# Transposing and splitting by token tile, moving the embedding product behind the mixer, and projecting the values first

**Profile.** How to read it: one execution, slowest core, us unless ns; L and a number is a source line. 1 busy time by engine, 2 the same in 40 slices (tenths; PEclk the granted TensorE clock), 3 DMA queues, 4 the chain that set the end, 5 groups by cost and what they waited for, 6 DMA issues and landing times. The chain is left out here.

```text
span 2485.9 us, 30329 instructions
## 1 busy us (share of the span) xinstructions
PE 2264.9 (91%) x12760; PEld 1910.3 (77%) x12760; DVE 1348.0 (54%) x1786; ACT 1122.9 (45%) x1571; POOL 136.7 (6%) x246
## 2 busy tenths in 40 slices
PE   5669999998878999979998998999988999989998
PEld 1247878777657998869987977997878997968986
DVE  4464353544354555566456675555555555565554
ACT  4245352332654444345344464443354443454442
POOL 1010000000200000000002000000300000000000
PEclk7788999999899999989999999999999999979999
DMA  8753353443223555515555503555534555525552
GB/s 306 170 170 102 119 182 123 152 155 117 96 68 98 190 186 178 181 42 185 189 179 178 173 18 114 186 189 171 164 103 123 187 186 169 188 69 157 186 187 102
DMA packets 222995, 375.18 MB, mean 151 GB/s; under 512 B 6963, under 2 KB 145499, under 8 KB 222731
## 3 DMA queue, kind: packets, MB, share of 16 engines
q1 hardware_dynamic: 216970, 354.56, 43.8%
q0 software_dynamic: 5888, 18.67, 2.8%
HBM read 370.03 MB, written 3.15 MB: 150 GB/s over the span
## 5 line engine op out<-in xcount | busy, mean ns | idle before, releaser
L1698 DVE TENSOR_TENSOR raw_split<-raw,hi 128x2048 fp32r<-128x2048 f32 x337 | 766.6, 2290 | 509.6 <-ACT hi L1185 509.4
L1185 ACT ACTIVATE hi<-raw 128x2048 fp32r<-128x2048 f32 x337 | 638.1, 1910 | 444.1 <-PE psum L463 308.3
L463 PE MATMUL psum<-hcols_split,hi 128*128 128x256 f32 (+1 forms) x4128 | 816.9, 298 | 6.4 <-DVE hcols_split L1748 3.4
L463 PEld LDWEIGHTS psum<-hcols_split,hi 128*128 128x128 f32 x4128 | 665.5, 193 | 32.8 <-issue 7.9
L463 PE MATMUL psum<-hcols_split,raw_split 128*128 128x256 f32 (+1 forms) x2064 | 612.5, 297 | 0.0
L463 PE MATMUL psum<-hi,work_split 128*128 128x512 f32 x1856 | 575.0, 389 | 0.0
L463 PEld LDWEIGHTS psum<-hcols_split,raw_split 128*128 128x128 f32 x2064 | 398.3, 193 | 9.6
L463 PEld LDWEIGHTS psum<-hi,work_split 128*128 128x128 f32 x1856 | 348.4, 188 | 72.2
L463 PE MATMUL psum<-raw_split,work_split 128*128 128x512 f32 x928 | 361.1, 389 | 0.0
L463 PE MATMUL psum<-hi,hcols_split 128*128 128x512 f32 (+1 forms) x1024 | 315.8, 389 | 19.7 <-DVE hcols_split L2076 12.0
L463 PEld LDWEIGHTS psum<-hi,hcols_split 128*128 128x128 f32 x1024 | 195.7, 196 | 61.3 <-issue 17.2
(11 more groups left out here) (294 smaller groups left out, 1554.9 us busy)
## 6 DMA issues: line engine op xcount, KB each, us to landing
raw<-in_mlp_w SPq DMA_DIRECT2D x128, 1024.0 KB, 5.4
raw<-in_w_ada SPq DMA_DIRECT2D x48, 1024.0 KB, 5.3
raw<-in_w_mlp_in SPq DMA_DIRECT2D x32, 1024.0 KB, 5.6
raw<-in_w_mlp_out SPq DMA_DIRECT2D x32, 1024.0 KB, 5.0
raw<-in_da_w_in SPq DMA_DIRECT2D x24, 1024.0 KB, 5.2
raw<-in_ple_gate_w SPq DMA_DIRECT2D x16, 1024.0 KB, 5.0
raw<-in_fox_w_in SPq DMA_DIRECT2D x12, 1024.0 KB, 5.3
raw<-in_nsa_w_in SPq DMA_DIRECT2D x10, 1024.0 KB, 5.3
```

The source lines that it names most:

```text
L463: return e.matmul(out_, lhs, rhs, start=start, stop=stop, skip_group_check=True)
L1185: act(hi[c % HI_SLOTS][:, :], raw[c % RAW_SLOTS][:, :], ACT.Copy).then_inc(*mark("chunk_hi", c))
L1698: e.tensor_tensor(twin(r), r, h.bitcast(F32), subtract).then_inc(*mark("chunk_lo", c))
```

**Starting point.**

| what | value |
|---|---|
| median of 3 runs | 2490.16 us (2487.61 to 2490.41) |
| profiled execution, its span | 2487.66 us, 2485.9 us |
| mean granted TensorE clock | 0.949 |
| TensorE busy (matmul) | 2264.9 us, 91% |
| VectorE, ScalarE busy | 1348.0 us (54%), 1122.9 us (45%) |
| TensorE waits for x (line 1719, before a transpose) | 27.4 us, 13 times, longest 2.7 |

**Computes.**

```python
for i in range(DEPTH_2):
    g = norm_g[i]
    h = rmsnorm(x, g[0])
    y = diff_attention(h, ...) or nsa_attention(h, ...) or forgetting_attention(h, ...)
    x = x + rmsnorm(y, g[1])
    y = jnp.square(jax.nn.relu(rmsnorm(x, g[2]) @ mlp_w1[i])) @ mlp_w2[i]
    x = x + rmsnorm(y, g[3])
    x = x + jax.nn.sigmoid(x @ ple_gate_w[i]) * (p[i] @ ple_w[i])
```

**Modification.** Transposes and splits of x go tile by tile (`turn_tile`), on all engines. The gate product and the value products begin with tile 0 and call the transposes of tile 1 in between; both take their first two chunks together. The product of `p` moves from behind the MLP to between mixer and MLP, with the take of its weight chunk on all three engines; its result is copied from PSUM to SBUF (`ple_y`), and `p` is loaded after the last scores and transposed within the output product. The values are projected before queries and keys in the differential and forgetting mixers; in the sparse mixer one of the two value projections goes first, and its other small products are put in another order (not shown, nor the hunks of the forgetting mixer).

```diff
         if i % 3 == 0:
+            plan_half_k(A["da_w_in_2"][i // 3], 2 * D, 3 * D)
             plan_stationary(A["da_w_in_2"][i // 3], 0, 2 * D)
-            plan_half_k(A["da_w_in_2"][i // 3], 2 * D, 3 * D)
...
+        def turn_tile(key, x_key, first_bank, t):
+            for k in range(KT):
+                bk = first_bank + k // 2
+                w.wait_ge(*at("x", x_key, t, k // 4))
+                if k % 2 == 0:
+                    bank_wait(bk)
+                step = e.transpose(bank(bk)[:, (2 * (k % 2) + t) * P:(2 * (k % 2) + t + 1) * P], x_rows[:, t, k * P:(k + 1) * P], ident[:, :])
+                if k % 2:
+                    step.then_inc(*mark("cols_turned", key, t, k // 2))
+                    freed[bk] = ("cols", key, t, k // 2)
...
+            if second_tile:
+                groups[:2] = [[0, 1]]
             for group in groups:
                 chunks = [take() for _ in group]
                 start, stop = begin and group[0] == 0, end and group[-1] == n_chunks - 1
...
                                 for m, (lhs, rhs) in enumerate(three([c[:, first_k + 2 * n + j, t * P:(t + 1) * P] for c in cols],
...
                         ticks.also(("chunk_used", n), ("y", key, 1, 1))
                 else:
-                    step.then_inc(*mark("chunk_used", chunks[0][0]))
...
-        def wide_values(i, cols_key, signal, after=None):
+        def wide_values(i, cols_key, signal, second_tile):
             for ch in range(2):
...
+                chunks = [take(), take()]
+                for t in range(TT):
+                    bk = 2 * ch + t
+                    bank_wait(bk)
+                    for k_half, (_, parts) in enumerate(chunks):
                         for j in range(4):
-                            w.wait_ge(*at("cols", cols_key, 2 * k_half + j // 2))
+                            w.wait_ge(*at("cols", cols_key, t, 2 * k_half + j // 2))
...
+                        if ch == 0 and t == 0 and k_half == 0:
+                            second_tile()
+                    step.then_inc(*mark("v_product", i, ch, t))
+                    freed[bk] = (signal, i, ch, t)
...
+                    ticks.also(("chunk_used", c), ("v_product", i, ch, 1))
+
+        def turn_p(i, bk):
+            w.wait_ge(*at("at_p", i))
...
+                    step = e.transpose(bank(bk)[:, (2 * k + t) * P:(2 * k + t + 1) * P], p_rows[:, t, k * P:(k + 1) * P], ident[:, :])
...
+        def differential(i, a, cols_key, second_tile):
+            wide_values(i, cols_key, "da_v", second_tile)
             for n in range(8):
                 columns_product(i, "qk_cols", (i, n), cols_key, n)
-            wide_values(i, cols_key, "da_v")
 
...
-            turn_cols(f"mix{i}", X_BEFORE[i], 4)
+            turn_tile(f"mix{i}", X_BEFORE[i], 4, 0)
+            second_tile = lambda: turn_tile(f"mix{i}", X_BEFORE[i], 4, 1)
...
+            turn_tile(f"mlp{i + 2}", f"mix{i}", 4 - y_first, 0)
+            _, parts = take()
             for t in range(TT):
                 for ch in range(2):
-                    freed[4 + 2 * t + ch] = ("ple_mixed", i, t, ch)
-            turn_cols(f"ple{i}", f"mlp{i + 2}", 0)
-            rows_product((slim_h, slim_l), KT, f"gate{i}", lambda n: ("cols", f"ple{i}", n))
+                    bk = y_first + 2 * t + ch
+                    w.wait_ge(*at("ple_lo", i))
+                    bank_wait(bk)
+                    for j in range(2):
+                        for m, (lhs, rhs) in enumerate(three([c[:, j, t * P:(t + 1) * P] for c in p_split], [half(c[:, j, :], ch) for c in parts])):
+                            step = mm(bank(bk), lhs, rhs, j == 0 and m == 0, j == 1 and m == 2)
+                    step.then_inc(*mark("ple_product", i, t, ch))
+                    freed[bk] = ("ple_y", i, t, ch)
+                    if t == 1 and ch == 0:
+                        turn_tile(f"mlp{i + 2}", f"mix{i}", 4 - y_first, 1)
+            ticks.also(("chunk_used", chunk[0] - 1), ("ple_product", i, 1, 1))
+            mlp(f"mlp{i + 2}", f"mlp{i + 2}")
+
+            turn_tile(f"ple{i}", f"mlp{i + 2}", 4, 0)
+            rows_product((slim_h, slim_l), KT, f"gate{i}", lambda n, t: ("cols", f"ple{i}", t, n), second_tile=lambda: turn_tile(f"ple{i}", f"mlp{i + 2}", 4, 1))
...
+        def turn_tile(key, gain, first_bank, t, *ready):
             for r in ready:
                 w.wait_ge(*at(*r))
+            ts = slice(t * P, (t + 1) * P)
             for b in range(KT // 2):
-                w.wait_ge(*at("cols_turned", key, b))
-                src = bank(first_bank + b).rearrange("p (k n) -> p k n", k=2)
+                src = bank(first_bank + b).rearrange("p (k n) -> p k n", k=2)[:, :, ts]
+                w.wait_ge(*at("cols_turned", key, t, b))
                 if gain is None:
...
+                    act(slim_h[:, 2 * b:2 * b + 2, ts], src, ACT.Copy).then_inc(*mark("cols_hi", key, t, b))
...
+                        step = act(slim_h[:, k, ts], src[:, j, :], ACT.Identity, scale=gain[:, k:k + 1])
+                    step.then_inc(*mark("cols_hi", key, t, b))
...
-            turn_cols(f"mlp{i + 2}", column(f"n2_{i}"), 4 - y_first, ("y", f"mix{i}", 1, 1))
+            take()
+            for t in range(TT):
+                turn_tile(f"mlp{i + 2}", column(f"n2_{i}"), 4 - y_first, t, ("y", f"mix{i}", 1, 1))
+                for ch in range(2):
+                    w.wait_ge(*at("ple_product", i, t, ch))
+                    act(half(ple_y[:, t, :], ch), bank(y_first + 2 * t + ch), ACT.Copy).then_inc(*mark("ple_y", i, t, ch))
...
-            mlp(f"mlp{i + 2}", ("x", f"mix{i}", 1, 1), turn_p)
-            rows_product(1)
+            mlp(f"mlp{i + 2}", ("x", f"mix{i}", 1, 1))
             for t in range(TT):
                 tail_squares(f"mlp{i + 2}", t, y_banks(t), lambda ch: ("y", f"mlp{i + 2}", t, ch))
-            turn_cols(f"ple{i}", None, 0, ("y", f"mlp{i + 2}", 1, 1))
+            for t in range(TT):
+                turn_tile(f"ple{i}", None, 4, t, ("y", f"mlp{i + 2}", 1, 1))
             rows_product(KT // 2)
...
+            if i < 3:
+                for t in range(TT):
+                    turn_tile(f"mix{i + 1}", column(f"n0_{i + 1}"), 4, t, ("y", f"gate{i}", 1, 1))
...
+        def tail(key, i, x, y, gain, junk, x_before, gain_ready, between=None):
             for ch in range(2):
                 w.wait_ge(*at("tail_square", key, i, ch))
                 w.wait_ge(*at(*gain_ready))
                 e.tensor_tensor(half(junk, ch), half(y, ch), half(gain, ch), mult).then_inc(*mark("tail_gain", key, i, ch))
+            if between:
+                between()
             for ch in range(2):
...
+                     lambda ch: ("x", x_key, t, ch), gain_ready, between if t == 1 else None)
...
+        def turn_tile(key, gain, first_bank, t, bs=range(KT // 2)):
+            ts = slice(t * P, (t + 1) * P)
+            for b in bs:
...
-                        step = e.scalar_tensor_tensor(slim_l[:, k, :], src[:, j, :], gain[:, k:k + 1], slim_h[:, k, :].bitcast(F32), mult, subtract)
...
+                        step = e.scalar_tensor_tensor(slim_l[:, k, ts], src[:, j, :], gain[:, k:k + 1], slim_h[:, k, ts].bitcast(F32), mult, subtract)
+                    step.then_inc(*mark("cols", key, t, b))
+                ticks.also(("cols", key, b), ("cols", key, t, b))
+
+        def add_and_turn(key, slot, x_key, gain_ready, cols_key, cols_gain, cols_bank, first_bank=0):
+            add_y(key, slot, x_key, gain_ready, first_bank, lambda: turn_tile(cols_key, cols_gain, cols_bank, 0, (0, 1)))
+            turn_tile(cols_key, cols_gain, cols_bank, 0, (2, 3))
+            turn_tile(cols_key, cols_gain, cols_bank, 1)
...
-
-            def turn_p():
-                w.wait_ge(*at("ple_hi", i))
-                e.tensor_tensor(p_split[1], bank(4).rearrange("p (k n) -> p k n", k=2), p_split[0].bitcast(F32), subtract).then_inc(*mark("ple_lo", i))
-
-            mlp(f"mlp{i + 2}", turn_p)
             take()
-            add_y(f"mlp{i + 2}", 1, f"mix{i}", ("at_gain1", f"n3_{i}"))
-            turn_cols(f"ple{i}", None, 0)
+            add_and_turn(f"mix{i}", 0, X_BEFORE[i], ("at_gain0", f"n1_{i}"), f"mlp{i + 2}", column(f"n2_{i}"), 4 - y_first, y_first)
+            mlp(f"mlp{i + 2}")
+            add_and_turn(f"mlp{i + 2}", 1, f"mix{i}", ("at_gain1", f"n3_{i}"), f"ple{i}", None, 4)
...
             for t in range(TT):
                 for ch in range(2):
                     th, x = work[:, t * D + ch * 512:t * D + ch * 512 + 512], half(x_rows[:, t, :], ch)
                     w.wait_ge(*at("ple_tanh", i, t, ch))
-                    w.wait_ge(*at("y", f"ple{i}", t, ch))
-                    e.scalar_tensor_tensor(th, th, 1.0, bank(4 + 2 * t + ch), add, mult).then_inc(*mark("ple_mixed", i, t, ch))
+                    w.wait_ge(*at("ple_y", i, t, ch))
+                    e.scalar_tensor_tensor(th, th, 1.0, half(ple_y[:, t, :], ch), add, mult).then_inc(*mark("ple_mixed", i, t, ch))
```

(211 more changed lines are left out.)

84 lines of the change are left out of this document (29 added, 55 removed).

**Effect.** Slower: a run takes 0.75% more time than it did.

The changed kernel takes 2508.49 us (median of 4 runs, 2505.99 to 2509.7) against 2490.13 before: ratio 1.0075, 95% interval 1.0057 to 1.0092. It is slower by 18.4 us. Its profiled execution has a span of 2506.6 us, the mean granted TensorE clock is 0.943 (0.949 before).

The account below looks back on a forecast made before the run. TensorE, busy 91% of the span, was taken to set the end, with its stops between sub-layers to be won. Terms of -12, +17, -5 and +4 us sum to +4 us: 2494 us expected, within 2470 to 2506.

Parts of the forecast that it names:

- The embedding's take stops VectorE at the mixer's end: Mixer-to-MLP stop: gains begin 5.1 us after y, 9.6 us lost instead of 5.4, four times, +17 us.
- The strongest way to the other side: Mixer's end: the take does not hold VectorE, the product covers the tail, stop about 2 us, kernel 2462 us.
- The joint between MLP and gate falls from 6.0 to 3.0 lost us: MLP-to-gate stop loses the embedding take: about 3.0 us lost instead of 6.0, four times, -12 us.
- The gate-to-mixer joints and the first entry win 5 us: Gate-to-mixer stops shrink by some 0.9 us each and the first entry by 2: -5 us.
- Values first cost +4 us, at the start of the scores: Mixers: values no longer separate the last projection from the scores, +1 us for four mixers, +4 us.

**Why the prediction was right in its direction and wrong in its size.**

The change made the kernel 18.4 us slower, and the forecast was 4 us, with 16 as its upper end. The main cause of the outcome is an order of work on ScalarE and VectorE that makes TensorE wait for chunk splits. At each mixer's end the take of the embedding's weight chunk, which first splits a later chunk, stands ahead of the tail (squares, gains, and the adding of y to x). Inside the value products, now first, the third and fourth chunk are split late. The change had cost 21.2 us at the mixers' ends (the embedding product not counted) and 21.2 us in the mixers, and had won 17.2 us around the gate product and 3.4 us in the MLPs. With that take moved behind the tail the kernel took 2467.3 us (41 less), with the value chunks split in time 2491.4 us (17 less), with both 2453.3 us, 1.45% faster than before the change. The sparse mixer's 7.8 us of the loss are not explained by these two.

- *The embedding's take stops VectorE at the mixer's end.* Right. VectorE waited 7.24 us for the split, the gains came 4.8 us after y (forecast 5.1) and TensorE stood for 6.8 us in each of the four layers. This joint lost 21.2 us over four layers, the product not counted, where 17 was forecast. What the forecast left out is the slower clock after the stop: in the last layer three quarters of the embedding product took 6.4 us instead of the 4.4 us with the take moved. Moving the take away brought the joint from some 16 us to 7.1, 37 us in all; the mixers, with their code as it was, were 8.5 us shorter too, at a higher granted clock.
- *The strongest way to the other side: without that hold 2462 us.* It did not happen, but the kernel with the take moved shows its price was near: 2467.3 us. In part that is luck: its mixers were still 12.7 us longer than before the change, which this price did not have, and the joints won more than it had.
- *The joint between MLP and gate falls from 6.0 to 3.0 lost us, -12 in all.* Right in kind: the gate product starts 2.1 us after y. From y to the end of the gate product 17.2 us were won in all, the embedding product not counted. The transposes of p, not in the forecast, left the MLPs (-3.4) and went into the mixers, where they take 0.35 us each time in the sparse and the forgetting one.
- *The gate-to-mixer joints and the first entry win 5 us.* Half wrong. The first entry fell from 5.9 to 2.1 us. In the later layers the first matmul comes 3.8 to 4.2 us after the gate, 4.1 before, and the transposes of tile 1, 1.0 us or more, then come inside the value product, so nothing is won.
- *Values first cost +4 us, at the start of the scores.* This is the step that failed: the forecast put all that the move of the values costs the mixers at this one term. The term itself was about right: the stop ahead of the scores is new and takes 0.8, 1.5 and 0.8 us in the differential and forgetting mixers, 3.1 us in all. What was missing is the other side of the move: the value products need four chunks where the projections of queries and keys began with one at a time, and they now meet the moment when ScalarE turns the second tile (2.2 us) and squares both tiles' rows (2.5 us) ahead of the third chunk's split. Both chunks of a pair must be there, so TensorE waits for two VectorE subtractions of 2.29 us. In the forgetting mixer VectorE stands 7.3 us ahead of them, waiting for small weights that the product needs only later. The stops are 2.2, 6.4 and 2.2 us in layers 0, 2 and 3, and the matmuls behind them are slow: in the forgetting mixer the granted clock was 0.50 for the next 4.8 us. The mixers became 21.2 us longer, where -5 and +4 were forecast. Values back behind queries and keys gave 16.0 us back, and the splits in time alone 17.1 us with the values still first: in these three layers it is not the order of the products but the order of the splits. The sparse mixer, 7.8 us longer, is not touched by the early split. It was 4.3 us shorter with its values back, and 3.8 us shorter at a higher clock with its code as it was, so what cost the time there stays open.

That ScalarE and VectorE work strictly in their queue's order is also what the Trainium skill states (Perfetto Trace Analysis, Tensor Engine Instruction, the remark at its end: ACT, DVE and GPSIMD "are strict FIFO"). The trace agrees: 7.24 us of idle VectorE with ready squares behind the waiting split.

**What to carry to other kernels.**

A take that looks ahead has two prices: the chunk it hands out, which is ready, and the split that it starts two chunks later, which waits for the product just running. Put it behind whatever the next product needs from the same engine. When a product is moved to where an engine turns or squares something, check when its third and fourth operand are ready, not only its first.

**What the runs showed of the hardware.**

The price of a stop is more than its length. Granted clock of TensorE (the column after the five engines) at the last mixer's end: the dense product before, the stop, the stretch after it, and the next:

```profile
2268.00:2278.80 10.80, 10.80 (x48) 8.61 (x46) 5.26 (x4) 5.35 (x8) 0.93 (x3) 1.00 0.23 78
2278.80:2285.60 6.80, 0.04 (x2) 0.04 (x1) 4.24 (x5) 2.48 (x3) 0.94 (x3) 0.68 0.82 263
2285.60:2291.50 5.90, 5.90 (x18) 5.03 (x19) 5.16 (x13) 2.77 (x9) 0.00 (x0) 0.50 0.16 52
2291.50:2296.00 4.50, 4.50 (x26) 3.77 (x26) 1.49 (x6) 2.75 (x10) 0.00 (x0) 0.99 0.00 0
```

After 6.8 us without work the engine ran at 0.50, the lower of its two levels (1.2 GHz), for 5.9 us: 8 transposes took 1.97 us instead of 1.03. The same joint with the take moved:

```profile
2245.20:2252.40 7.20, 7.20 (x41) 6.20 (x40) 5.21 (x16) 5.62 (x20) 0.94 (x3) 1.00 0.84 261
```

There the clock stayed at 1.00. The Trainium skill (TensorE: Matmul & The Clock Gate, Part 1) says that the throttled state is the default and activity releases it; the rows at 0.50 and 0.99 agree.
